# Sample memory attention hosted in the second dense group, with a new pace for the hosted work

**Trace summary.** One profiled execution on the slowest core, in us unless ns is written; L12 is line 12 of the kernel. 1 busy time (PEld: TensorE's weight loads), 2 busy tenths in 40 slices (PEclk: granted clock), 3 DMA queues, 4 the chain that ended last, 5 costly groups with the idle time before them and its releaser, 6 DMA issues.

```text
span 1699.8 us, 20964 instructions
## 1 busy us (share of the span) xinstructions
PE 1546.3 (91%) x7694; PEld 1160.7 (68%) x7694; DVE 740.7 (44%) x1502; ACT 541.9 (32%) x859; POOL 680.0 (40%) x446
## 2 busy tenths in 40 slices
PE   6899999999999999999899999999746887699994
PEld 4677776577789878677667776777524545577773
DVE  6600010069810165686457637833117777410224
ACT  5622222312222243323143243243413543321221
POOL 2655542123433566676555455613201111133341
PEclk8999999999999999999999999999956888899997
DMA  6545541223323677776545474423761564722222
GB/s 212 174 117 146 148 140 50 65 64 113 115 86 100 202 215 235 218 221 189 188 127 172 120 225 142 146 93 106 262 168 46 180 198 156 281 87 83 78 86 105
DMA packets 137822, 249.08 MB, mean 147 GB/s; under 512 B 26526, under 2 KB 59410, under 8 KB 134446
## 3 DMA queue, kind: packets, MB, share of 16 engines
q10 hardware_dynamic: 66928, 122.86, 23.2%
q1 hardware_dynamic: 54162, 73.09, 13.4%
q0 software_dynamic: 16640, 51.92, 10.6%
HBM read 204.15 MB, written 43.66 MB: 146 GB/s over the span
## 4 chain that ended last, share of the span: by engine, by line
PE 76%; DVE 10%; DMA 5%; ACT 4%; issue 2%; POOL 1%; ACTq 1%; SPq 1%; DVEq 0%; POOLq 0%
PE acc L457 15%; PE acc L459 15%; PE acc L458 15%; PE acc L445 4%; PE acc L446 4%; PE acc L453 3%; PE acc L455 3%; PE acc L454 3%; PE ps_a L1312 1%; POOL w_lo L408 1%; ACT z_tile L500 1%; PE ps_c L1156 1%; PE ps_c L1393 1%; PE ps_a L1840 1%; PE acc L2251 1%
## 5 line engine op out<-in xcount | busy, mean ns | idle before, releaser
L408 POOL TENSOR_TENSOR w_lo<-w_raw,w_hi 128x1024 fp32r<-128x1024 f32 (+1 forms) x200 | 468.9, 2344 | 749.0 <-ACT w_hi L404 748.7
L457 PE MATMUL acc<-w_hi,x_hi 128*128 128x512 f32 (+1 forms) x1216 | 473.7, 390 | 3.7 <-POOL w_lo L408 1.9
L459 PE MATMUL acc<-w_hi,x_lo 128*128 128x512 f32 (+1 forms) x1216 | 464.5, 382 | 0.0
L458 PE MATMUL acc<-w_lo,x_hi 128*128 128x512 f32 (+1 forms) x1216 | 463.9, 381 | 0.0
L404 ACT CAST w_hi<-w_raw 128x1024 fp32r<-128x1024 f32 (+1 forms) x200 | 204.3, 1021 | 722.4 <-PE acc L446 679.6
L457 PEld LDWEIGHTS acc<-w_hi,x_hi 128*128 128x128 f32 x1216 | 229.5, 189 | 68.8 <-issue 19.3
L459 PEld LDWEIGHTS acc<-w_hi,x_lo 128*128 128x128 f32 x1216 | 229.1, 188 | 45.0
L458 PEld LDWEIGHTS acc<-w_lo,x_hi 128*128 128x128 f32 x1216 | 229.3, 189 | 41.9 <-issue 0.7
L445 PE MATMUL acc<-w_hi,x_hi 128*64 128x512 f32 (+1 forms) x368 | 142.1, 387 | 0.0
L446 PE MATMUL acc<-w_lo,x_hi 128*64 128x512 f32 (+1 forms) x368 | 141.4, 385 | 0.0
L453 PE MATMUL acc<-x_hi,w_hi 128*128 128x512 f32 x256 | 105.6, 413 | 0.0
(11 more groups left out here) (498 smaller groups left out, 1971.1 us busy)
## 6 DMA issues: line engine op xcount, KB each, us to landing
w_raw<-in_w_in ACTq DMA_DIRECT2D x136, 512.0 KB, 3.8
w_raw<-in_w_out ACTq DMA_DIRECT2D x32, 512.0 KB, 3.6
z_prompt<-z_tile ACTq DMA_DIRECT2D x52, 256.0 KB, 2.7
arena<-z_prompt SPq DMA_DIRECT2D x4, 2088.0 KB, 11.1
w_raw<-in_w_mem_kv ACTq DMA_DIRECT2D x16, 512.0 KB, 4.2
arena<-q_sample POOLq DMA_DIRECT2D x32, 256.0 KB, 4.1
w_raw<-in_w_in ACTq DMA_DIRECT2D x16, 300.0 KB, 3.0
x_in<-in_x_prompt SPq DMA_DIRECT2D x4, 1024.0 KB, 5.2
```

What stands on the lines that cost most here:

```text
L408: nc.gpsimd.tensor_tensor(out=w_lo[:, c % 2, :, 0:w], in0=w_raw[:, c % RAWS, :, 0:w], in1=w_hi[:, c % 2, :, 0:w].bitcast(F32), op=ALU.subt ...
L457: nc.tensor.matmul(acc[m][:, 0:w], xh, wh, start=first, stop=False)
L458: nc.tensor.matmul(acc[m][:, 0:w], xh, wl, start=False, stop=False)
L459: last = nc.tensor.matmul(acc[m][:, 0:w], xl, wh, start=False, stop=end)
```

**Old kernel.**

| what | value |
|---|---|
| median of 3 runs | 1693.8 us (1693.52 to 1695.03) |
| the profiled execution: time | 1701.46 us |
| the profiled execution: span | 1699.8 us |
| TensorE matmul busy | 1546.3 us, 91% of the span |
| VectorE, ScalarE, GpSimd busy | 740.7, 541.9, 680.0 us |
| chain that ended last, by engine | PE 76%, DVE 10%, DMA 5%, ACT 4% |
| granted TensorE clock, mean | 0.95 |

**Task.**

```python
z = rms_norm(x, g_pre) @ w_in            # split into the columns of three head groups
qk, conv_state = causal_conv(m_qk, hist, conv_w, conv_b)
m_out, (C, n, m) = mlstm_mixer(qk, m_v, m_o, m_if, b_if, head_norm, carry0, chunk)   # 4 heads x 256
a_out = sparse_attend(q, k[top_k(indexer)], v[top_k(indexer)], valid)                # 4 heads x 128
c_out = mem_attend(c_q, mk, mv)                                                      # 4 heads x 128
...
def mem_attend(q, mk, mv):               # sample: 8 sequences, 256 memory tokens each
    logits = einsum('bthd,bmhd->bhtm', q, mk) * MEM_DH ** -0.5
    return einsum('bhtm,bmhd->bthd', softmax(logits), mv)
...
mix = concat([m_out * silu(m_gate), a_out * silu(a_gate), c_out * silu(c_gate)])
y = x + rms_norm(mix @ w_out, g_post)
```

**Patch.** The sample's memory attention becomes pieces of the first chain, after the prompt and the gates; its buffers move from the dense group's own input tiles (still read then) into the arena, with five key/value buffers in place of three, and SyncE's queue loads them. The first chain gets three places a chunk where it had two, and the second two where it had one, on TensorE, ScalarE and VectorE; pauses and piece counts are raised. GpSimd takes two steps a chunk where it took one: its key rows still come one a chunk, its value rows two a chunk. The sample's mLSTM inputs are all loaded at once, right after the last projection columns are stored; head 0's queries, keys and values are loaded before that. The gate columns of a head signal a semaphore of their own. The conv rows are turned in a piece of their own at the end.

```diff
-                    if m == nm - 1:
+                    if m == nm - 1 or m == (nm - 1) // 2 - 1:
                         next(steps[1], None)
                     if m == (nm - 1) // 2 or m == nm - 1 or (often and m == 0):
                         next(steps[0], None)
...
         def gpsimd_tile(pool, n, steps=iter(())):
             for c in range(CH):
                 gpsimd_lo(pool, n, c, width(n))
+                next(steps, None)
                 next(steps, None)
...
-        PREP_PIECES, TOPK_PIECES = 5, 12
+        PREP_PIECES, TOPK_PIECES = 8, 16
...
-        k_mem = [mem_kv[:, :, 0:AW], mem_kv[:, :, AW:2 * AW], part(xh_free, 4224, [NMEM // P, AW])]
+        k_mem = [mem_kv[:, :, 0:AW], mem_kv[:, :, AW:2 * AW]] + [place(MEM0 + 7180 + i * 1024, [NMEM // P, AW]) for i in range(3)]
...
-        def gpsimd_mem_in(pool):
-            pool.wait_ge(o_stored, 16 * 2 * MT)
-            pool.wait_ge(mem_out, 16 * 2 * NMEM // P)
+        def sync_mem_in(sp):
+            sp.wait_ge(mem_out, 16 * 2 * NMEM // P)
             for i in range(2 * NB):
                 b = i % NB
-                if i == 2:
-                    pool.wait_ge(chunk_used, CH * N_Y0)
...
         def sync_mlstm_s(sp):
-            sp.wait_ge(mem_out, 16 * 2 * NMEM // P)
-            sp.wait_ge(mix_stored, 2 * 16 * H)
             sp.dma_start(s_nat, z_s[0:R, 0:5 * MW]).then_inc(sm_in, 16)
-            sp.dma_start(s_low, z_s[R:2 * R, 0:5 * MW // 2]).then_inc(sm_in, 16)
+            for i, low in enumerate(s_low):
+                sp.dma_start(low, z_s[R:2 * R, LOW_AT[i]:LOW_AT[i + 1]]).then_inc(sm_in, 16)
             sp.dma_start(causal_s, C["causal_s"]).then_inc(sm_in, 16)
-            sp.wait_ge(*at("s_added"))
-            sp.dma_start(s_low, z_s[R:2 * R, 5 * MW // 2:5 * MW]).then_inc(sm_in, 16)
-            sp.dma_start(s_hist, I["state_conv"][0].rearrange("b j c -> (b j) c")).then_inc(hist_in, 16)
-            sp.dma_start(n_nat, I["state_mlstm_n"][0].rearrange("b h d -> (b h) d")).then_inc(hist_in, 16)
+            sp.dma_start(s_hist, I["state_conv"][0].rearrange("b j c -> (b j) c")).then_inc(sm_in, 16)
+            sp.dma_start(n_nat, I["state_mlstm_n"][0].rearrange("b h d -> (b h) d")).then_inc(sm_in, 16)
...
-        ROWS_AT = 4
+        ROWS_AT = 8
...
-        GATE_GAPS = (4, 3, 3)
+        GATE_GAPS = (4, 5, 6)
+        GATES_AT, MEM_AT = 4, 18
...
-        PROMPT_PAUSE = 8
+        PROMPT_PAUSE = 12
...
@@ TensorE
-            steps = (chain(tensor_prompt(pe), hosted_pause(2), gates_and_queries()), chain(hosted_pause(ROWS_AT), tensor_gather(pe)))
+            steps = (chain(tensor_prompt(pe), hosted_pause(GATES_AT), gates_and_queries(), tensor_mem_s(pe), tensor_conv_rows(pe)),
+                     chain(hosted_pause(ROWS_AT), tensor_gather(pe)))
             for n in range(N_B0, N_Y0):
-                tensor_tile(pe, n, tile_kind(n), steps)
+                tensor_tile(pe, n, tile_kind(n), steps, often=True)
             run(steps[0])
             run(steps[1])
-            run(mem_s)
```

More of the change, by code:

```diff
@@ L532, in scalar_tile @@
                 next(steps[1], None)
+                next(steps[1], None)
                 for _ in range(3 if often else 2):
@@ L1065, in vector_gather @@
                 yield
+                yield
             dve.wait_ge(new_in, 16 * H * (2 * NB + 1))
@@ L1075, in vector_gather @@
             nc.vector.tensor_scalar(soft[:, 1:2], soft[:, 0:1], -1.0, None, ALU.mult).then_inc(reached("max_s"), 1)
-            yield
-            yield
+            yield from hosted_pause(4)
             dve.wait_ge(*at("exp_s"))
@@ L1096, in vector_gather @@
                 yield
+            vector_gather_out(dve)
+            yield
         def tensor_gather(pe):
-            yield from hosted_pause(R)
+            yield from hosted_pause(2 * R)
             pe.wait_ge(row_scored, R)
@@ L1123, in scalar_gather @@
             nc.scalar.activation(gate_s, gate_s, ACT.Silu).then_inc(reached("gate_ready"), 1)
-            yield from hosted_pause(R + 1)
+            yield from hosted_pause(2 * R + 2)
             act.wait_ge(*at("max_s"))
@@ L1133, in gpsimd_gathers @@
                 yield
-            yield from hosted_pause(2)
+                yield
+            yield from hosted_pause(4)
             for r in range(R):
@@ L1248, in vector_prompt_prep @@
             yield
-            yield from hosted_pause(4 if m == 0 else 3)
+            yield from hosted_pause(7 if m == 0 else 6)
         def tensor_prompt_turn(pe, m):
@@ L1477, in hybrid_decoder_step @@
         cq_in = place(X_OFF, [2, AW], R)
-        cq_low = place(10 * (S + R) + 13324, [2, AW], R)
+        MEM0 = 10 * (S + R)
+        cq_low = place(MEM0 + 5120, [2, AW], R)
         SPR = NB * (R + NQ)
-        q_spread = place(10 * (S + R), [H * SPR])
-        k_mem = [mem_kv[:, :, 0:AW], mem_kv[:, :, AW:2 * AW], part(xh_free, 4224, [NMEM // P, AW])]
+        q_spread = place(MEM0, [H * SPR])
+        k_mem = [mem_kv[:, :, 0:AW], mem_kv[:, :, AW:2 * AW]] + [place(MEM0 + 7180 + i * 1024, [NMEM // P, AW]) for i in range(3)]
@@ L1482, in hybrid_decoder_step @@
         KS = len(k_mem)
[L1483 to L1490, removed]
+        kt_mem = place(MEM0 + 2048, [2 * H, NMEM]).rearrange("p (s h) c -> p s h c", s=2)
@@ L1491, in hybrid_decoder_step @@
+        lg_c = place(MEM0 + 10252, [NMEM])
+        pr_c = place(MEM0 + 10252 + NMEM, [NMEM])
+        o_c = place(MEM0 + 6816, [AD])
+        gate_c = place(MEM0 + 6300, [AD])
+        p_spread = [place(MEM0 + 11034, [H * SPR]), place(MEM0 + 12404, [H * SPR])]
+        (km_turned, kt_ready, cv_done) = (
+            sem(n) for n in ("km_turned", "kt_ready", "cv_done"))
         km_in = [sem(f"km_in{i}") for i in range(KS)]
-        def gpsimd_mem_in(pool):
-            pool.wait_ge(o_stored, 16 * 2 * MT)
-            pool.wait_ge(mem_out, 16 * 2 * NMEM // P)
+        def sync_mem_in(sp):
+            sp.wait_ge(mem_out, 16 * 2 * NMEM // P)
@@ L1507, in vector_mem_s, with vector_mem_queries @@
-        def vector_mem_s(dve):
-            dve.wait_ge(cq_loaded, 32)
+                sp.dma_start(k_mem[i % KS], src).then_inc(km_in[i % KS], 16)
+        def vector_mem_queries(dve):
+            dve.wait_ge(mc_in, 16 * N_MC)
             nc.vector.tensor_tensor(out=cq_in, in0=cq_in, in1=cq_low, op=ALU.add).then_inc(reached("cq_ready"), 1)
@@ L1519, in vector_mem_s @@
             yield
-            for m in range(MT + 1):
-                dve.wait_ge(z_stored[m], 16 * (N_Y0 - N_A0))
+        def vector_mem_s(dve):
+            dve.wait_ge(g_turned, 2)
             for t in range(2):
                 dlink(nc.vector.memset(p_spread[t], 0.0))
+            yield from hosted_pause(2 * NB + 1)
             dve.wait_ge(cl_used, NB)
@@ L1527, in vector_mem_s @@
             nc.vector.tensor_scalar(soft[:, 5:6], soft[:, 4:5], -1.0, None, ALU.mult).then_inc(reached("cmax"), 1)
+            yield from hosted_pause(3)
             dve.wait_ge(*at("cexp"))
@@ L1534, in vector_mem_s @@
             last.then_inc(reached("ps_ready"), 1)
+            yield from hosted_pause(NB + 1)
             dve.wait_ge(cv_done, NB)
@@ L1539, in vector_mem_s, with tensor_mem_queries @@
             yield
-        def tensor_mem_s(pe):
+        def tensor_mem_queries(pe):
             pe.wait_ge(*at("cq_ready"))
-            pe.wait_ge(g_copied, 6)
+            pe.wait_ge(g_copied, 5)
             for h in range(H):
@@ L1547, in tensor_mem_s @@
             yield
+        def tensor_mem_s(pe):
             pe.wait_ge(*at("qs_ready"))
             pe.wait_ge(*at("g_cols"))
+            pe.wait_ge(*at("mixed_s"))
             def turn(b):
@@ L1560, in turn, with logits @@
                     last.then_inc(km_turned, 1)
[L1562 to L1566, removed]
+            def logits(b):
                 pe.wait_ge(kt_ready, 2 * (b + 1))
-                if b == 0:
-                    pe.wait_ge(*at("mixed_s"))
                 for h in range(H):
@@ L1574, in tensor_mem_s @@
                 last.then_inc(cl_used, 1)
+            for b in range(NB + 1):
+                if b:
+                    logits(b - 1)
+                if b < NB:
+                    turn(b)
                 yield
-            yield
+                yield
+            yield from hosted_pause(2)
             pe.wait_ge(*at("cexp"))
@@ L1592, in tensor_mem_s @@
                 last.then_inc(cv_done, 1)
-                if b % 2:
-                    yield
+                yield
         cl_used, mem_out = sem("cl_used"), sem("mem_out")
@@ L1607, in scalar_mem_s @@
                 yield
-            yield
+                yield
+            yield from hosted_pause(1)
             act.wait_ge(*at("cmax"))
@@ L1612, in scalar_mem_s @@
             nc.scalar.activation(gate_c, gate_c, ACT.Silu).then_inc(reached("gate_c_ready"), 1)
-            yield from hosted_pause(2 + NB // 2)
+            yield from hosted_pause(NB + 5)
         GW = S + R
@@ L1665, in hybrid_decoder_step @@
```

(118 more changed lines are left out.)

42 lines of the change are left out of this document (13 added, 29 removed).

**Effect.** Run time went up by 1.2%.

The changed kernel took 1714.83 us, median of 4 runs (1712.98 to 1719.21), beside 1693.66 us for the kernel before: a ratio of 1.012 with a 95% interval of 1.0105 to 1.0135. It is slower by 21 us, where 1675 us was forecast.

A forecast was written before the change was run, and what follows sets the result against it. TensorE was taken to bound the second dense group, with a waiting stretch behind it. From 1693.8 us, minus 28 net for the move, minus 3 for the clock, plus 12 for the pace: about 1675 us, range 1658 to 1692.

The forecast's parts named there:

- The waiting stretch behind the dense group: From the last dense matmul to the turning of the sample's mLSTM inputs: 66 us shrinks to some 18, saving 48.
- the last evacuation, its store and the issuing of the loads: Behind the dense group: evacuation and store of the last columns stay, about 3.5 us, estimated from the store's 2.7 us.
- the loads: Loads still in the waiting stretch, 10.18 us before; with more transfers at once, 11 to 12 us.
- the add: First add before the sample's rows are turned: 2.82 us stays; the second load and add no longer stand ahead.
- TensorE's work of the memory attention: Moved into the TensorE-bound second dense group: 24.6 us at clock 0.80 become about 20 us at full clock.
- A shorter idle: Behind the shortened waiting stretch: the clock may stay up, worth some 3 us.
- The pace: Dense group: three places a chunk squeeze the prompt's attention from about 73 chunks into 58; charged 12 us.
- a full VectorE: Busiest dense stretch: VectorE, 39.80 us of 50 before, would be full, so TensorE waits longer at index, top-k, attention pieces.
- The way to a slower kernel: VectorE and GpSimd saturate over 53 chunks, 0.8 us each, 42 us instead of 12: about 1705 us; slower given 0.08.

**Why the prediction was wrong.**

The forecast was 1675 us; the measured time is 1714.8 us, 21 us slower than before. The main cause is the faster pace of the work that the dense group had hosted already (three places a chunk for the prompt's attention in place of two, two places for the sample's gathered rows in place of one): with that pace alone on the old kernel, the memory attention left where it was, the kernel took 1740.9 us beside 1696.7, 44 us more. The move of the memory attention gives 25 us of it back (the ratio of the changed kernel, 1.012, over 1.0268 with the pace alone).

- **The waiting stretch behind the dense group was to shrink from 66 to about 18 us.** Right in the sum, 17.5 us in the trace, and partly by luck in its terms: the last evacuation, its store and the issuing of the loads took 7.1 us where 3.5 were put down, the loads 7.6 us where 11 to 12 were, and the add 2.8 us as forecast.
- **TensorE's work of the memory attention was to cost about 20 us inside the group.** Right: the eleven chunks that hold its pieces took 20.9 us over the 6.38 us that a chunk without hosted work takes, and TensorE waited only 0.9 us in them.
- **A shorter idle was to give back 3 us through the clock.** No row stood behind that figure, and it did not come: in the first 33 us after the turning of the sample's rows the granted clock was 0.50, the lower level, in both kernels, and from the turning to the end it took 431.2 us, against 428.9 before.
- **The pace was charged 12 us.** This is the step that failed, the term of the sum that was mis-sized: it measured 44 us. The prompt's pace alone measured 38 us (1734.8 us), the row chain's alone 26 us (1720.9 us). The prompt's pieces were squeezed much as assumed, from 67 chunks to 52 in the traces; what was too low is the price. TensorE's waits in the group rose from 19.8 to 49.5 us.
- **The reason given for that charge was a full VectorE.** That was wrong in the main. In the 50 us that had been VectorE's busiest it held 39.57 us of work after the change, as before (39.80), and TensorE did not wait in it. With some 57 us of VectorE's work taken out of the 300 us in which the first prompt tiles run, the dense group took 702.7 us instead of 704.2, and 20.5 of the 24.6 us of waits there remained; the kernel was 3 us faster by the medians, 9 by the ratios. Where the reason holds, it is small: in one later stretch VectorE did come to 44.13 us of 50, and TensorE waited 3.8 us for it there, and waits for the preparation of the prompt's inputs fell by 3.8 us with the lighter VectorE.
- **What stands in its place: pieces too close together for their hand-overs.** This is read from the traces; no run kept the pace and set the pieces further apart. A hosted piece is one step of a chain that goes from TensorE to ScalarE to VectorE and back, and the dense matmuls stand behind it in TensorE's order. What counts is whether each engine gets to its step before TensorE comes to the next, and an engine with time to spare can still be late. ScalarE and GpSimd have steps of the dense group in the same order. At the head of a tile ScalarE first evacuates five accumulators and rounds a chunk of weights, so a step of the prompt's index scoring came at 697.08 us and TensorE waited 3.9 us for it; leaving out the new place in the first chunk of each tile took the kernel to 1706.7 us, while leaving one out in the fifth chunk gave 1712.9 (the traces of the two are closer, 694.8 and 696.8 us for the group against 704.2). VectorE stood 5.1 us at a load and then had some 8 us of other work before a row's addition, for which TensorE waited 6.5 us. GpSimd waited 58.6 us within 200 us for row sums before its value gathers, which the old kernel did not do at all there; of that, TensorE saw little directly, 2.4 us of waits for GpSimd in the whole group.
- **The way to a slower kernel** was named with 42 us for the pace and 1705 us. Its size was near what the pace cost, its mechanism (VectorE and GpSimd saturated over all the chunks) was not what came, and it was held to be too unlikely.

The Trainium skill's page "PSUM — Partial Sum Buffer", section "Engine vs sequencer instructions", says that the queues of ScalarE, VectorE and GpSimd are strictly first in, first out, and that matmuls start and complete in program order. The changed kernel's trace agrees: ScalarE does the index scoring's step only behind the five evacuations and the rounding, and TensorE's dense matmuls stay behind the piece that waits 3.9 us for it.

What stays open: how the 44 us divide. Leaving out the new place at the head of each tile gave back about 9 us, but in the traces the group was then only 2 us shorter than with a place left out in mid-tile, so how much of this belongs to the head of a tile is not settled. The rest lies in the other attention and index pieces and in the value rows, and the two halves of the pace overlap (38 and 26 us alone, 44 together) in a way that no run here takes apart.

**What to carry to other kernels.**

Work hosted beside a bound engine is better priced by its waits at each piece than by the busy shares of the engines that help (here the waits made some 29 of the 39 us by which the old hosted work grew): before the pieces are packed closer, look at the shortest distance between two dependent pieces and at what else each helping engine must do in that time, above all at tile boundaries. When a pace is raised to make room for something, try the pace alone: here it cost 44 us for a move worth 25.

**What the runs showed of the hardware that was not expected.**

- After a wait of about 4 us TensorE ran at the lower of its two clock levels for some microseconds: after the wait of 3.9 us dense matmuls took 0.63 us instead of 0.39, at a granted clock of 0.50 from 698 to 701 us, and by 702 us it was 1.00 again. In all the change added little of this: 46 dense matmuls of 0.55 us or more in the group against 35 before, at about 0.2 us each some 2 us more.
- After the dense group TensorE stayed at the lower level for the first 33 us from the turning of the sample's rows, at a granted clock of 0.50 in both kernels, though the stretch of waiting before it had shrunk from 66 to 17.5 us.
- The halves of a cost need not add up: 38 us and 26 us alone made 44 us together.
